# The second mixer of a two-block transformer kernel rewritten: 64-token pair products, two heads at a time, low parts on VectorE, one list of steps for each engine

### What is the reference?

```python
h = rmsnorm(x, norm_mix[layer])
hq, hf, hi, hg, sq, sk, sv, iq, ik, iw, mq = split_in(h @ w_in[layer])
...
def hgrn2_mix(q, f_logit, i, g, lb, out_gain):          # 4 heads of 128
    log_f = jnp.logaddexp(jnp.log(lb), jnp.log1p(-lb) + jax.nn.log_sigmoid(z))
    k = (1.0 - lb) * jax.nn.sigmoid(-z)
    qf = jax.nn.silu(q.astype(f32))
    def step(S, inp):
        b = jnp.cumsum(gc, axis=2)
        o_inter = jnp.einsum('bhck,bhkv->bhcv', qc * jnp.exp(b), S)
        diff = b[:, :, :, None, :] - b[:, :, None, :, :]
        decay = jnp.exp(jnp.where(causal[:, :, None], diff, -jnp.inf))
        A = jnp.einsum('bhtk,bhtsk,bhsk->bhts', qc, decay, kc)
        o = o_inter + jnp.einsum('bhts,bhsv->bhtv', A, vc)
...
def dsa_mix(q, k, v, iq, ik, iw, q_gain, k_gain):       # 4 heads of 64, 8 index heads
    s = jnp.einsum('bqhd,bsd->bqhs', iqb.astype(f32), ik32)
    score = jnp.einsum('bqh,bqhs->bqs', iwb, jax.nn.relu(s))
    _, idx = lax.top_k(jnp.where(visible[None], score, -jnp.inf), topk)   # 64 keys of each query
    ...                                                 # softmax attention over them
def mem_mix(qm, mem_n, w_kv, q_gain, k_gain):           # 4 heads of 64 over 256 memory rows
...
x = x + (mixed @ w_out[layer]).astype(x.dtype)          # then an FFN
```

### What was edited?

The one list per mixer becomes three, one for each of TensorE, ScalarE and VectorE, for the first mixer too. In the second mixer the weights come in groups of one chunk instead of two; GpSimd does nothing any more: all low parts of the weights and the decayed keys are VectorE's. The sums of log decays are split into two float32r parts (`lfhi`, `lflo`) against a float32r table. The pair products work on 64-token halves: two 64x64 products a level for six levels and the diagonal, and one 64x64 block for the widest level; ScalarE places the pieces into `AT`. Index heads, scores and probabilities go two heads at once on the two halves of the rows. In the first block the two column halves of `w_out` are interleaved and the transposes of the merged branches take other banks.

```diff
+        elif n != "hf":
+            stream(n, part=1)
...
-        MIX2 = [("gemm", "hi", 0), ("exp", "k"), ("sums", "hq"),
-                ("gemm", "hi", 1), ("exp", "q"), ("turn", "hk"), ("sums", "hi"),
-                ("gemm", "iqb", 0), ("turn", "hq"), ("decay", 0),
-                ("gemm", "iqb", 1), ("pairs", 0), ("decay", 1), ("sums", "iqb"),
-                ("gemm", "sviq", 0), ("pairs", 1), ("decay", 2),
-                ("gemm", "sviq", 1), ("hout", 0), ("pairs", 2), ("decay", 3), ("sums", "sviq"),
-                ("gemm", "mq", 0), ("turn", "iq"), *[("index", h) for h in range(4)], ("pairs", 3), ("decay", 4),
...
+        ORDER2["pe"] = [("gemm", "hi", 0), ("gemm", "hi", 1), ("gemm", "hi", 2), ("gemm", "hi", 3), ("turn", "hk"),
+                        ("gemm", "iqb", 0), ("decay", 0), ("gemm", "iqb", 1), ("gemm", "iqb", 2), ("turn", "hq"),
+                        ("decay", 1), ("gemm", "iqb", 3), ("pairs", 0), ("gemm", "sviq", 0), ("gemm", "sviq", 1),
+                        ("pairs", 1), ("decay", 2), ("gemm", "sviq", 2), ("hout", 0), ("gemm", "sviq", 3),
...
+        ORDER2["dve"] = [("gemm", "hi", 0), ("sums", "hq"), ("exp", "k"), ("gemm", "hi", 1), ("gemm", "hi", 2),
+                        ("exp", "q"), ("gemm", "hi", 3), ("decay", 0), ("gemm", "iqb", 0), ("gemm", "iqb", 1),
+                        ("pairs", 0), ("gemm", "iqb", 2), ("gemm", "iqb", 3), ("decay", 1), ("gemm", "sviq", 0),
+                        ("gemm", "sviq", 1), ("pairs", 1), ("decay", 2), ("gemm", "sviq", 2), ("gemm", "sviq", 3),
+                        ("pairs", 2), ("decay", 3), ("hout", 0), ("gemm", "mq", 0), ("index", 0), ("pairs", 3),
+                        ("gemm", "mq", 1), ("index", 1), ("decay", 4), ("gemm", "mq", 2), ("gemm", "mq", 3),
...
+                        ("best", 4), ("decay", 7), ("pv", 9), ("gemm", "hg", 2), ("gemm", "hg", 3), ("pairs", 7),
+                        ("best", 5), ("best", 6), ("hout", 3), ("best", 7), ("chosen", 0), ("log", "g"),
+                        ("hgrn norm", 0), ("scores", 10), ("exp", "g"), ("scores", 11), ("divide", 10),
+                        ("hgrn norm", 1), ("divide", 11), ("pv", 10), ("gemm", "wo2_0", 0), ("out", 0), ("out", 2),
+                        ("gemm", "wo2_1", 0), ("gemm", "wo2_0", 1), ("gemm", "wo2_1", 1), ("gemm", "wo2_0", 2),
+                        ("gemm", "wo2_1", 2), ("pv", 11)]
...
+                rows, b = (slice(0, 64), slice(64, P)), g % 2
+                q, k = (mqT[:, b], mkT[:, b]) if whole(g) else (sqkT[:, b], sqkT[:, 2 + b])
+                for t, c0, n in pair_parts(g):
+                    mm = [nc.tensor.matmul(X[i][:, c0:c0 + n], q[r, t * P:(t + 1) * P], k[r, 0:n], start=True, stop=True)
+                          for i, r in enumerate(rows)]
...
             merged_T(0)
-            pe.wait_ge(*at("bank1 free", "mergedT"))
-            gemm("wo1_0", 0)
+            gemm("wo1_0", 0, norm="merged")
             merged_T(1)
-            pe.wait_ge(*at("bank3 free", "mergedT"))
-            gemm("wo1_0", 1)
-            before_norm("ffn1", "wo1_1")
+            gemm("wo1_1", 0)
+            gemm("wo1_0", 1, norm="merged")
+            gemm("wo1_1", 1, between=lambda: norm_T("ffn1", 0), between_at=1)
...
+            def index(p):
+
+                rows = (slice(0, 64), slice(64, P))
+                for i in range(2):
+                    claim(i, f"index {p}")
+                for t, c0, n in ((1, 0, S), (0, S, P)):
+                    mm = [nc.tensor.matmul(X[i][:, c0:c0 + n], iqT[r, p, t * P:(t + 1) * P], ikT[r, 0:n],
+                                           start=True, stop=True) for i, r in enumerate(rows)]
...
-                    pe.wait_ge(sem("hgrn table in"), 16)
+                    pe.wait_ge(*at("hgrn table", "0"))
                 for b in range(2):
                     claim(b, f"decay {u}")
                     c = C_HC + t * P + b * 512
-                    full(nc.tensor.matmul(X[b][:, :], logf[:, t, h * P:(h + 1) * P], hgc[:, c:c + 512],
-                                          start=True, stop=True), b, f"decay {u}")
+                    table = hgr[:, c:c + 512]
+                    nc.tensor.matmul(X[b][:, :], lfhi[:, t, h * P:(h + 1) * P], table, start=True, stop=False)
+                    full(nc.tensor.matmul(X[b][:, :], lflo[:, t, h * P:(h + 1) * P], table, start=False, stop=True),
+                         b, f"decay {u}")
 
             def hgrn_pairs(u):
 
                 h, t = u // 2, u % 2
-                pe.wait_ge(*at("q decayed", f"{u}"))
-                pe.wait_ge(*at("k decayed", f"{u}"))
-                for b in range(2):
-                    claim(2 + b, f"pairs {u}")
-                    for c in range(4):
-                        n, ts = 4 * b + c, slice(t * P, (t + 1) * P)
-                        k, q = (kd[:, n, :], qd[:, n, :]) if n < LEVELS else (hkT[:, h, ts], hqT[:, h, ts])
-                        mm = nc.tensor.matmul(X[2 + b][:, c * P:(c + 1) * P], k, q, start=True, stop=True)
-                    full(mm, 2 + b, f"pairs {u}")
+                pe.wait_ge(*at("decayed", f"{u}"))
+                claim(2, f"pairs {u}")
+                for n in range(1, LEVELS + 1):
+                    for r in range(2):
+                        own, ts = slice(64 * r, 64 * r + 64), slice(t * P + 64 * r, t * P + 64 * r + 64)
+                        k, q = (kd[:, n, own], qd[:, n, own]) if n < LEVELS else (hkT[:, h, ts], hqT[:, h, ts])
+                        nc.tensor.matmul(X[2][own, (n - 1) * 64:n * 64], k, q, start=True, stop=True)
+                full(nc.tensor.matmul(X[2][0:64, LEVELS * 64:512], kd[:, 0, 0:64], qd[:, 0, 64:P], start=True, stop=True),
+                     2, f"pairs {u}")
                 if t == 1:
-                    claim(0, f"cross {h}")
-                    full(nc.tensor.matmul(X[0][:, 0:P], kx[:, :], qx[:, :], start=True, stop=True), 0, f"cross {h}")
+                    claim(3, f"cross {h}")
+                    full(nc.tensor.matmul(X[3][:, 0:P], kx[:, :], qx[:, :], start=True, stop=True), 3, f"cross {h}")
...
+                q, k = [b[:, h, t * P:(t + 1) * P] for b in (hqT, hkT)]
+                V.tensor_tensor(qd[:, :, :], dec[:, 1 - t:8 - t, :], q.unsqueeze(1).to_broadcast([P, LEVELS, P]), ALU.mult)
+                V.tensor_tensor(kd[:, :, :], dec[:, 1 - t:8 - t, :], k.unsqueeze(1).to_broadcast([P, LEVELS, P]), ALU.mult)
+                if t == 0:
+                    ins = V.tensor_tensor(kx[:, :], dec[:, 0, :], k, ALU.mult)
+                else:
                     ins = V.tensor_tensor(qx[:, :], dec[:, 7, :], q, ALU.mult)
...
             def weights(u):
 
-                h, t = u // 2, u % 2
-                dve.wait_ge(*(at("weights summed", f"{u - 1}") if u else at("hgrn q", "0")))
-                for b in range(2):
-                    dve.wait_ge(*at(f"bank{2 + b} full", f"pairs {u}"))
-                    done(V.tensor_tensor(masked[:, 4 * b:4 * b + 4, :], X[2 + b].rearrange("p (l s) -> p l s", s=P),
-                                         hgc[:, C_HM + b * 512:C_HM + (b + 1) * 512].rearrange("p (l s) -> p l s", s=P),
-                                         ALU.mult), f"bank{2 + b} free", f"pairs {u}")
-                dve.wait_ge(*at("bank3 free", f"pairs {u}"))
-                if h:
-                    dve.wait_ge(*at("bank1 full", f"hout {h - 1}"))
-                done(V.tensor_reduce(AT[:, t, :], masked.rearrange("p l s -> p s l"), AX.X, ALU.add),
+                n = LEVELS * 64
+                dve.wait_ge(*at("bank2 full", f"pairs {u}"))
+                if u:
+                    dve.wait_ge(*at("weights summed", f"{u - 1}"))
+                done(V.tensor_tensor(masked[:, :], X[2][:, 0:n], hgc[:, C_HM:C_HM + n], ALU.mult), "pairs masked", f"{u}")
+                dve.wait_ge(*at("pairs masked", f"{u}"))
+                if u > 1:
+                    dve.wait_ge(*at("weights placed", f"{u - 2}"))
+                done(V.tensor_reduce(near[:, u % 2, :], masked.rearrange("p (l s) -> p s l", s=64), AX.X, ALU.add),
                      "weights summed", f"{u}")
...
-                        G.tensor_tensor(wlo[:, low % SPLIT, 0:c["nk"], 0:c["n"]], raw[:, low % RAW, 0:c["nk"], 0:c["n"]],
-                                        whi[:, low % SPLIT, 0:c["nk"], 0:c["n"]].bitcast(F32), ALU.subtract)\
-                            .then_inc(sem("lo ready"), 1)
...
-                    ins = G.tensor_tensor(kd[:, :, :], dec[:, 1 - t:8 - t, :],
-                                          k.unsqueeze(1).to_broadcast([P, LEVELS, P]), ALU.mult)
...
```

More of the change, by code:

```diff
@@ L286, in program @@
         a2.close()
-        a3 = ExitStack()
+        a3, a4 = ExitStack(), ExitStack()
+        lflo = sb("lflo", [P, T, 512], F32R, where=a4)
+        a4.close()
         logf = sb("logf", [P, T, 512], where=a3)
@@ L294, in program @@
         qd, kd = sb("qd", [P, LEVELS, P], where=a3), sb("kd", [P, LEVELS, P], where=a3)
-        masked = sb("masked", [P, 8, P], where=a3)
```

(126 more changed lines are left out.)

444 lines of the change are left out of this document (224 added, 220 removed).

### What does the profiler show before the change?

One profiled execution on the slowest core, in us unless ns is written; L12 is line 12 of the kernel. 1 busy time (PEld: TensorE's weight loads), 2 busy tenths in 40 slices (PEclk: granted clock), 3 DMA queues, 4 the chain that ended last, 5 costly groups with the idle time before them and its releaser, 6 DMA issues.

```text
span 842.2 us, 10581 instructions
## 1 busy us (share of the span) xinstructions
PE 779.6 (93%) x3775; PEld 637.5 (76%) x3775; DVE 543.4 (65%) x799; ACT 469.4 (56%) x724; POOL 86.4 (10%) x52
## 2 busy tenths in 40 slices
PE   7998889997999999999999798787869999999998
PEld 4886769985788888888887676565646888888886
DVE  4777765858368777775555569887673776665640
ACT  3756577783267877773545735352543776666430
POOL 0023000000000000000000156543231000000000
PEclk6999989999999999999999899897679999999999
DMA  8668353535067554565565433311001766554730
GB/s 276 211 194 267 104 142 130 184 109 174 25 222 235 179 179 162 197 200 175 161 215 167 125 100 101 100 50 51 25 26 51 236 224 199 181 176 176 247 134 25
DMA packets 70986, 129.14 MB, mean 153 GB/s; under 512 B 5576, under 2 KB 17824, under 8 KB 70817
## 3 DMA queue, kind: packets, MB, share of 16 engines
q1 hardware_dynamic: 70366, 125.91, 46.1%
q10 hardware_dynamic: 578, 2.69, 0.9%
HBM read 127.54 MB, written 1.05 MB: 153 GB/s over the span
## 4 chain that ended last, share of the span: by engine, by line
PE 74%; DVE 13%; ACT 8%; issue 2%; DMA 2%; POOL 1%; ACTq 0%; DVEq 0%; POOLq 0%
PE acc L486 21%; PE acc L488 21%; PE acc L487 21%; DVE b_wlo L1376 3%; PE banks L805 2%; ACT b_whi L939 1%; PE banks L818 1%; PE banks L629 1%; PE banks L503 1%; PE banks L549 1%; DVE b_ss L1447 1%; DVE b_qraw L1454 1%; DVE b_qraw L1461 1%; POOL b_rp L1929 1%; DVE b_spare L1777 1%
## 5 line engine op out<-in xcount | busy, mean ns | idle before, releaser
L1376 DVE TENSOR_TENSOR b_wlo<-b_raw,b_whi 128x1024 fp32r<-128x1024 f32 (+4 forms) x222 | 252.9, 1179 | 101.8 <-ACT b_whi L939 100.7
L939 ACT ACTIVATE b_whi<-b_raw 128x1024 fp32r<-128x1024 f32 (+4 forms) x244 | 235.2, 1002 | 77.8 <-PE acc L488 22.4
L486 PE MATMUL acc<-b_whi,b_hhi 128*128 128x512 f32 (+4 forms) x528 | 204.7, 388 | 8.4 <-DVE b_hlo L1750 4.7
L487 PE MATMUL acc<-b_whi,b_hlo 128*128 128x512 f32 (+4 forms) x528 | 198.2, 375 | 0.0
L488 PE MATMUL acc<-b_wlo,b_hhi 128*128 128x512 f32 (+4 forms) x528 | 198.0, 375 | 0.0
L486 PEld LDWEIGHTS acc<-b_whi,b_hhi 128*128 128x128 f32 x528 | 101.0, 191 | 28.6 <-DVE b_hlo L1750 5.2
L486 PE MATMUL acc<-b_whi,b_ohi 128*128 128x512 f32 (+1 forms) x272 | 107.4, 395 | 6.5 <-DVE b_wlo L1376 2.9
L487 PEld LDWEIGHTS acc<-b_whi,b_hlo 128*128 128x128 f32 x528 | 101.1, 191 | 16.0 <-issue 1.5
L488 PEld LDWEIGHTS acc<-b_wlo,b_hhi 128*128 128x128 f32 x528 | 100.8, 191 | 15.8
L487 PE MATMUL acc<-b_whi,b_olo 128*128 128x512 f32 (+1 forms) x272 | 104.5, 384 | 0.0
L488 PE MATMUL acc<-b_wlo,b_ohi 128*128 128x512 f32 (+1 forms) x272 | 104.4, 384 | 0.0
(11 more groups left out here) (247 smaller groups left out, 866.6 us busy)
## 6 DMA issues: line engine op xcount, KB each, us to landing
b_raw<-in_w_in SPq DMA_DIRECT2D x48, 512.0 KB, 4.6
b_raw<-in_w_ffn_up SPq DMA_DIRECT2D x40, 512.0 KB, 4.7
b_raw<-in_w_ffn_in SPq DMA_DIRECT2D x40, 512.0 KB, 4.6
b_raw<-in_w_ffn_down SPq DMA_DIRECT2D x22, 512.0 KB, 5.5
b_raw<-in_w_ffn_out SPq DMA_DIRECT2D x22, 512.0 KB, 4.4
b_raw<-in_w_out SPq DMA_DIRECT2D x16, 512.0 KB, 3.7
b_raw<-in_w_in SPq DMA_DIRECT2D x12, 412.0 KB, 4.3
b_raw<-in_w_in SPq DMA_DIRECT2D x8, 410.0 KB, 4.5
```

The lines of the kernel that those rows point to most:

```text
L486: nc.tensor.matmul(o, a, wh, start=first, stop=False)
L487: nc.tensor.matmul(o, b, wh, start=False, stop=False)
L939: A(whi[:, n % SPLIT, 0:c["nk"], 0:c["n"]], raw[:, n % RAW, 0:c["nk"], 0:c["n"]], ACT.Copy)\
L1376: V.tensor_tensor(wlo[:, n % SPLIT, 0:c["nk"], 0:c["n"]], raw[:, n % RAW, 0:c["nk"], 0:c["n"]], whi[:, n % SPLIT, 0:c["nk"], 0:c["n"]].bit ...
```

### What were the times without the change?

| | value |
|---|---|
| time, median of 3 | 847.26 us |
| profiled execution: its own time / span in the trace | 844.03 / 842.2 us |
| PE busy | 779.6 us, 93% of the span |
| VectorE busy | 543.4 us, 65% |
| ScalarE busy | 469.4 us, 56% |
| GpSimd busy | 86.4 us, 10% |
| chain that ended last | PE 74%, VectorE 13%, ScalarE 8% |
| 540 to 580 us: PE busy, granted clock | 30.91 of 40 us, 0.88 |
| 580 to 620 us: PE busy, granted clock | 29.18 of 40 us, 0.76 |
| 126 to 260 us (first mixer): PE busy, clock | 126.40 of 134 us, 0.99 |
| 300 to 540 us: PE busy, clock | 224.91 of 240 us, 0.97 |

### What did the forecast say?

The prediction took TensorE plus the waits of its chain with VectorE and ScalarE to bound the second mixer. Decay sums 7, heads 3, idle time 12 and clock 2 made 24 us off 847: 823 us, 804 to 842 in 8 of 10 cases.

### Did it help?

Change in run time: -5.6%.

The changed kernel takes 798.59 us in the median of four runs (795.64 to 800.7) against 846.06 us for the kernel before on the same occasions: ratio 0.9439 with a 95% interval of 0.9404 to 0.9474, 47.5 us off. The profiled spans are 796.9 and 842.2 us. The forecast was 823 us.

A forecast was written before the change was run, and what follows sets the result against it.

The forecast's parts named there:

- the work on two heads at once: Second mixer, TensorE: scores, index and probabilities of two heads at once should save 3 us.
- the pair products: Second mixer, TensorE: 14.3 us of pair products become more and smaller matmuls; nothing was counted for them.
- the decay sums: Second mixer, TensorE: 32 records, 18.8 us, stay, but float32r passes cost about half, some 7 us on the path.
- the clock: Second mixer: a higher granted clock, 0.74 at 570 to 590 us before, was to give 2 us.
- That shorter TensorE work counts in full: Second mixer: TensorE plus chain waits set the end, so shorter TensorE work counts in full, VectorE's where TensorE waits.
- near even: Second mixer: VectorE, busy 115 us in the 166 us read, takes GpSimd's work, loses slow operations and ends near even.
- What it takes over: Second mixer: VectorE takes about 16 low parts at 1.2 us and eight decayed keys from GpSimd, near 29 us.
- what it loses: Second mixer, VectorE: decayed queries lose 7 us, masked sums 11 of 15.6, the masking about 6.
- the masked sum: Second mixer, VectorE: 1954 ns over 1024 columns, called slow while GpSimd works; over 448 columns the sums lose 11 us.
- The 12 us of idle time expected back: Second mixer: of TensorE's 27 us idle in the 166 us read, 12 were expected back.
- The way to the slower side: Second mixer: low parts behind selection and softmax on VectorE make TensorE wait for each chunk, 862 us; slower 0.11.

### Why was the prediction wrong in size?

The forecast was faster, 823 us with a range of 804 to 842, 24 us less than before; measured were 798.59, 47.5 us less. The direction was right and most of the mechanisms it named were there; its sum missed about half. The step that failed is the size of its terms: the work on two heads at once was put at 3 us and took 13.1 us off TensorE's busy time, the pair products were counted at nothing, without a reason, and took 6.7 off, and the first block, worth some 7 to 9 us, was in no term. In the traces the sum closes. In the second mixer TensorE is busy 27.1 us less, where 12 were forecast (7 for the decay sums, 3 for the heads, 2 for the clock), and idle 12.2 us less, where 12 were forecast; the first block gives 6.7 us and the rest of the kernel takes 0.7 back, 45.3 us of the span in all.

**The main cause.** 39.3 of the 45.3 us by which the profiled span fell lie in the second mixer with its output product (196.3 to 157.0 us): TensorE has less work there, and it waits less. The waits that fell are those that ScalarE ended, from 16.4 to 5.7 us, while ScalarE waited 38.6 us for VectorE before and 17.9 after; those that VectorE ended stayed at 19.4 and 19.5. Of the 27.1 us of busy time, 20.3 are work at the full clock (each matmul counted to the start of the next and weighted by the granted clock), and 6.8 are what running at 1.2 GHz costs, 17.9 us before and 11.1 after. Two parts of the schedule hold 17 us of the stretch each: with GpSimd given its 22 low parts back alone, the kernel took 815.12 us and the stretch 174.3; with one list for all three engines alone, 813.62 us and 173.9. In neither did TensorE's work change (122.9 and 122.6 us at the full clock, 122.8 in the changed kernel); its idle time rose from 23.1 us to 35.7 and 37.6, about the 35.3 of before, and what it waited for VectorE to 30.8 and 31.3. The third part is TensorE's work, 20.3 us less at the full clock: with 13.2 us of such work added, the stretch grew by 7.6, so its worth in the changed kernel is near 12 us (an estimate, 20.3 times 7.6/13.2). The three come to more than 39.3, so they overlap and no part has a share of its own. The removal of GpSimd's work alone, in the kernel before, was worth 7.4 us of time.

Point by point:

- That shorter TensorE work counts in full was the step on which the sum rested, and in the changed kernel it does not hold. This alone would have made the forecast too large, not too small. With 13.2 us of TensorE work added, the stretch grew by 7.6 us and the time by 9.8; turning the order of the pair products added 4.1 us and nothing that the spread of the runs shows (799.06 us). Fourteen more VectorE operations, 7.3 us of busy time, gave 6.5 us of time and 9.8 of the stretch. So at that place VectorE's line binds more than TensorE's. Whether TensorE's work counted in full in the kernel before was not tried.
- Two of TensorE's three terms were read too small (busy time, each matmul cut at the start of the next). The work on two heads at once was put at 3 us; scores, index, probabilities and their transposes lost 13.1, of which 8.5 at the full clock, as the two heads' matmuls start 7 ns apart. The pair products were put at nothing and lost 6.7, since they work on two 64-token halves that overlap: with the halves issued one after the other, 4.1 us of work at the full clock came back. The decay sums were put at 7 us and lost 5.6. The lower clock was put at 2 us; what it costs fell by 6.8, part of which is in the terms just named.
- That VectorE would end "near even" missed by 17 us: 134.6 to 117.2. What it takes over was put at 29 us and came to 31, 22 low parts and the decayed keys, but what it loses was counted for three groups, 24 us, where seven lose 38; the rest lies in smaller groups and in operations that overlap. Left out were gains, index accumulations and small products that GpSimd had stretched (a 128x512 product by the head gains from 2772 to 691 ns, a 128x128 product of a decay with the queries from 1565 to 286). And the 1954 ns of the masked sum were put down to GpSimd wrongly: with GpSimd idle in the kernel before, it takes 1930. That sum became cheaper only because it has 448 columns instead of 1024 (954 ns), so it lost 8.0 us and not the 11 expected.
- The 12 us of idle time expected back agree with the 12.2 measured, but by luck: no step of the forecast works them out, they were taken of 27 us in a shorter stretch where this one has 35.3, and the separate lists, without which 14.5 us of idle time return, had no price in the sum at all.
- The first block was left out. With it alone put back the kernel took 807.77 us, 9.2 us more: in the change its mixer lost 9.6 us and the first output product 2.9, while the FFN behind it, which now waits 4.2 us in one place for the second half of the norm, gave 5.8 back.
- The way to the slower side, low parts in line behind VectorE's other work, was not seen: TensorE waits 2.2 us in one place for them in the second mixer, and 1.8 in the kernel before.

What stays open: how the gain would be split among the parts if each were put into the kernel before, but for GpSimd's; whether a better single list would hold most of what the three lists gave; and what the decay sums in two float32r parts, the two heads at once and the weights in groups of one chunk are worth in time, as none of them was put back by itself.

### What carries over to other kernels?

When GpSimd and VectorE share elementwise work, price the move by VectorE's own operations next to it in the trace, not by what is moved: 22 operations fewer left VectorE busier here (120.6 against 117.2 us). When one list drives all engines, look for single long waits between steps; giving each engine its own order was worth 17 us in one stretch, against the one list that was tried, with no operation changed. And after a change that shortens several engines, ask anew which engine binds, by adding work to each: 13.2 us more on TensorE, which had most of the chain before, cost six to seven tenths of their length, while work added to VectorE cost about all of it. The shares of the chain that ended last are a weak guide then: with the same code in the stretch, TensorE's was 58.2 us in one trace and 82.3 in another.

### What did the runs show of the hardware that was not expected?

- GpSimd slows only some VectorE operations. With the 22 low parts on GpSimd, those with two inputs in SBUF were stretched from 481 to 1145 ns, 691 to 2077 and 286 to 1371 on the mean; the masking, with one input in PSUM, and the sum, with one input, were not (624 and 952 ns against 621 and 954). The stretched ones wait for the end of the GpSimd operation: a 128x128 product that began 0.88 us into one took 2474 ns and ended 0.14 us behind it, where it takes 283 with GpSimd idle. The Trainium skill, "SBUF — State Buffer", section "SBUF: two separate sides", says that a VectorE operation with two SBUF inputs and a GpSimd operation that reads SBUF take a shared pair of ports in turn, each for its whole length; the measured split by operands and the time of the wait agree. Two inputs are not the whole of it: a scaling of 256 columns, with one tensor and one value a row as inputs, took 1160 ns beside GpSimd and 350 without.
- Matmuls of two heads on different 64 rows, or of two halves of the pair products on different 64 columns, overlap, also across a distance in the queue. Issued one head after the other, four records at a time, the heads' matmuls still overlapped (the second 13 ns behind the first), and their time did not change (11.1 us against 11.0 at the full clock); with 14 records of one half of the pair products issued first, the second half started 0.64 us later and the work grew from 9.5 to 13.5 us.
- The sum over levels is dear for its size: 1930 ns from 1024 columns to 128 results of eight strided terms each, and 954 from 448 columns to 64 of seven, with GpSimd idle; a sum of 1024 columns to eight results of 128 terms in a row took 1219 ns in the kernel before. Whether the stride or the number of results makes it was not tried.
